# A new order of work around the long convolution of a hybrid trunk, and first loads that wait for tiles of x

**Profile.** The page is one execution under the profiler, slowest core; times in us unless marked ns, Lnnn a source line. Parts: engine busy times, 40 slices in busy tenths (PEclk is TensorE's granted clock), DMA queues, the critical chain, the costliest instruction groups (busy, mean ns, idle before and its releaser), DMA issues.

```text
span 4410.9 us, 69549 instructions; the slowest of 8 cores (4405.0 to 4410.9 us)
## 1 busy us (share of the span) xinstructions
PE 4169.2 (95%) x24576; PEld 2251.7 (51%) x24576; DVE 2406.0 (55%) x4392; ACT 1532.3 (35%) x2623; POOL 575.2 (13%) x574
## 2 busy tenths in 40 slices
PE   5889999999889999999988999999998799999998
PEld 2545555445454555545545555554554455555454
DVE  4675464554567455455456735545455672654545
ACT  4554112522455311242245531234234552123323
POOL 1620000000161000000026100000003500000000
PEclk9999999999999999999998999999999899999999
DMA  9214222324831232222663223223266222222224
GB/s 175 44 25 58 28 38 44 57 39 90 167 48 35 39 39 45 39 44 39 132 125 52 40 29 39 45 39 58 36 155 105 38 50 31 28 45 39 49 39 150
DMA packets 255299, 266.65 MB, mean 60 GB/s; under 512 B 10864, under 2 KB 247536, under 8 KB 254192
## 3 DMA queue, kind: packets, MB, share of 16 engines
q0 software_dynamic: 197120, 164.64, 26.6%
q1 hardware_dynamic: 57840, 97.56, 7.8%
HBM read 389.04 MB, written 46.66 MB: 99 GB/s over the span
## 4 chain that ended last, share of the span: by engine, by line
PE 77%; DVE 11%; issue 5%; ACT 4%; SPq 1%; DMA 1%; DVEq 0%; ACTq 0%
PE bank L557 68%; PE bank L639 5%; PE bank L584 2%; DVE S L1023 2%; DVE tmpD L984 1%; DVE tmpD L1012 1%; ACT stg L784 1%; DVE ab L943 1%; DVE mbuf L978 1%; ACT tmpA L758 1%; PE bank L672 1%; PE bank L697 1%; PE bank L597 1%; SPq L1348 1%; DVE mbuf L967 1%
## 5 line engine op out<-in xcount | busy, mean ns | idle before, releaser
L557 PE MATMUL bank<-xn,wring 128*128 128x424 bf16 (+2 forms) x15360 | 2871.6, 345 | 58.4 <-DVE tmpD L984 25.7
L557 PEld LDWEIGHTS bank<-xn,wring 128*128 128x128 bf16 x15360 | 1476.7, 99 | 1363.6 <-issue 122.9
L557 PE MATMUL bank<-S,wring 128*128 128x424 bf16 (+1 forms) x3520 | 705.3, 343 | 10.6 <-ACT tmpD L826 10.6
L842 ACT ACTIVATE tmpA<-bank,colh 128x424 f32<-128x424 f32 (+1 forms) x480 | 291.6, 612 | 986.2 <-PE bank L557 937.7
L1289 POOL DMA_DIRECT2D wring<-w_in x152 | 134.8, 890 | 2934.9 <-PE bank L557 2510.5
L557 PEld LDWEIGHTS bank<-S,wring 128*128 128x128 bf16 x3520 | 344.6, 98 | 297.2 <-issue 15.2
L1042 DVE SCALAR_TENSOR_TENSOR tmpA<-tmpA,bank 128x424 f32<-128x424 f32 (+1 forms) x320 | 190.2, 595 | 487.9 <-PE bank L557 485.1
L1038 DVE SCALAR_TENSOR_TENSOR mbuf<-tmpA,bank 128x424 bf16<-128x424 f32 (+1 forms) x160 | 94.7, 594 | 312.3 <-PE bank L557 311.6
L557 PE MATMUL bank<-mbuf,wring 128*128 128x424 bf16 (+1 forms) x1280 | 252.6, 342 | 0.0
L639 PE MATMUL bank<-wring,xn 128*128 128x512 bf16 (+1 forms) x1088 | 244.7, 379 | 0.0
L1152 DVE TENSOR_TENSOR ab<-bank,tmpA 128x424 bf16<-128x424 f32 (+1 forms) x160 | 93.4, 584 | 247.0 <-PE bank L557 219.9
(11 more groups left out here) (113 smaller groups left out, 3451.0 us busy)
## 6 DMA issues: line engine op xcount, KB each, us to landing
wring<-w_in POOLq DMA_DIRECT2D x56, 1024.0 KB, 11.1
wring<-w_in POOLq DMA_DIRECT2D x96, 512.0 KB, 10.1
xsc<-S SPq DMA_DIRECT2D x72, 212.0 KB, 9.8
S<-xsc SPq DMA_DIRECT2D x72, 212.0 KB, 8.9
S<-x SPq DMA_DIRECT2D x48, 212.0 KB, 14.4
nao<-sca SPq DMA_DIRECT2D x4, 2176.0 KB, 23.2
BiasB<-toep POOLq DMA_DIRECT2D x16, 512.0 KB, 12.8
squared<-toep POOLq DMA_DIRECT2D x16, 512.0 KB, 5.2
```

Source lines behind the costliest of these rows:

```text
L557: ins = mm(b[:, 0:n], lhsT=W[:, k, col0:col0 + 128], rhs=rhs[k], start=(k == 0), stop=(k == NCH - 1))
L842: act(out=g[:, 0:n], in_=banks[s][:, 0:n], func=AF.Tanh, bias=colh[:, l % 2, j, br:br + 1], scale=0.5).then_inc(A["gate"].sem, A["gate"].t ...
```

**Old kernel.**

| | before |
|---|---|
| time, median of 2 (lowest to highest) | 4738.02 us (4649.87 to 4826.18) |
| the profiled execution's own time | 4412.43 us |
| its span, slowest core | 4410.9 us |
| TensorE matmul busy | 4169.2 us (95%) |
| VectorE busy | 2406.0 us (55%) |
| ScalarE busy | 1532.3 us (35%) |
| GpSimd busy | 575.2 us (13%) |
| granted clock, mean of each core | 0.977 to 0.980 |

**Computes.**

```python
def mixer_layer(x, conv_a_past, conv_c_past, lw):
    xn = rms_norm(x, norm_g)
    h = einsum("bld,de->ble", xn, w_in)          # D = 1024, 13 * D columns
    a_val, a_gate, z_a, u, v, z_b, gb, gc, hc, z_c, gates = split(h)
    a = a_val * sigmoid(a_gate)                   # branch A
    a_conv, new_a = causal_dwconv(a, conv_a_past, w_conv_a)      # width 31
    p_a = (silu(layer_norm(a_conv + b_conv_a)) * silu(z_a)) @ w_proj_a
    vn = layer_norm(v)                            # branch B, chunks of 128
    p_b = (u * spatial_gate(vn, w_s, b_s) * silu(z_b)) @ w_proj_b
    c_conv, new_c = causal_dwconv(gc * hc, conv_c_past, w_conv_c)  # branch C, width 3
    p_c = (gb * c_conv * silu(z_c)) @ w_proj_c
    g = sigmoid(gates + b_gate)                   # three merge gates
    m = g[0] * p_a + g[1] * p_b + g[2] * p_c
    return x + m @ w_out, new_a, new_c, vn        # 4 layers, then a final rms_norm
```

**Patch.** Steps keep their arithmetic; what changes is the order of the list, the split of some steps, and the waits in front of the first loads. `tout` is split into the transpose (`tout`, VectorE) and ScalarE's two passes over it (`toa`). The transposes `tin` of blocks 0 and 1 come in pieces; each piece waits for the `spread` piece that read its part of the buffer. `conv` stands behind the third `glu` unit of a block in place of the second. The gates of the first projection run 5 units ahead in place of 3 for the first 16 units. Around the last chunk of branch B the two matmul groups of the first `ub` units stand before the last spatial products. In the last stage of a layer up to 5 squares are left open in places. In the program's first loads, weight blocks 1, 2 and 3 wait until tiles 15, 22 and 31 of x have landed, the states follow weight block 1 in place of 0, and the copy of old states to the output moves behind the layer norm of branch A.

```diff
@@ -260,41 +260,49 @@
                 nx = norms(ti + 2) if ti + 2 < 5 else iter(())
                 for c in range(2):
                     w.append(("glu", 0, c, ti))
+                    if c == 0:
+                        w.append(("tin", 0, 0, ti))
                     drip(NCH)
                     for _ in nx:
                         break
             finish()
-        w += [("oldstate", l), ("tin", l, 0, None)]
-        w += [("expand", l, 0, q) for q in range(4)]
         for c in range(2, NCH):
             for ti in TI:
                 w.append(("glu", l, c, ti))
+                if ti < 2 and c == 2:
+                    w += [("spread", l, 0, 2 * ti), ("spread", l, 0, 2 * ti + 1), ("expand", l, 0, 2 * ti), ("expand", l, 0, 2 * ti + 1)]
                 if ti == 0 and c > 2:
-                    w.append(("spread", l, c - 2, 3))
+                    w += [("expand", l, c - 2, 3), ("toa", l, c - 3, 2), ("spread", l, c - 2, 2)]
+                elif ti == 1 and c > 2:
+                    w += [("toa", l, c - 3, 3), ("spread", l, c - 2, 3), ("convs", l, c - 3)]
+                elif ti > 2:
+                    w += [("toa", l, c - 2, ti - 3), ("spread", l, c - 1, ti - 3)]
                 w.append(("tin", l, c, ti))
-                if ti == 0:
+                if ti == 0 and c > 2:
+                    w += [("tout", l, c - 3, 3), ("sred", l, c - 3, 1)]
+                elif ti == 1:
                     if c == 2:
-                        w += [("spread", l, 0, h) for h in range(4)] + [("tin", l, 1, None)]
-                    else:
-                        w += [("expand", l, c - 2, 3), ("convs", l, c - 3)]
-                elif ti == 1:
-                    w += [("sred", l, c - 2, 0), ("conv", l, c - 2), ("tout", l, c - 2, 0)]
-                else:
-                    w += [("spread", l, c - 1, ti - 2), ("tout", l, c - 2, ti - 1), ("expand", l, c - 1, ti - 2)]
-                    if ti == 3:
-                        w.append(("sred", l, c - 2, 1))
-        w += [("spread", l, 6, 3), ("expand", l, 6, 3), ("convs", l, 5), ("cu", l, 0, 0), ("sred", l, 6, 0), ("conv", l, 6)]
-        w += [("tout", l, 6, 0), ("expand", l, 7, 0), ("tout", l, 6, 1), ("cu", l, 0, 1), ("expand", l, 7, 1)]
-        w += [("spread", l, 7, 0), ("tout", l, 6, 2), ("spread", l, 7, 1), ("tout", l, 6, 3), ("expand", l, 7, 2), ("sred", l, 6, 1)]
-        w += [("cu", l, 0, 2), ("expand", l, 7, 3), ("spread", l, 7, 2), ("convs", l, 6), ("spread", l, 7, 3)]
-        w += [("ro", l, "ap"), ("ro", l, "as")]
-        w += [("sred", l, 7, 0), ("cu", l, 0, 3), ("conv", l, 7), ("tout", l, 7, 0), ("tout", l, 7, 1)]
-        w += [("sred", l, 7, 1), ("cu", l, 0, 4), ("tout", l, 7, 2), ("tout", l, 7, 3)]
-        w += [("convs", l, 7), ("cu", l, 1, 0)]
+                        w += [("tin", l, 1, 0), ("tin", l, 1, 1)]
+                    w.append(("sred", l, c - 2, 0))
+                elif ti == 2:
+                    w += [("conv", l, c - 2), ("tout", l, c - 2, 0), ("expand", l, c - 1, 0)]
+                    if c == 2:
+                        w += [("tin", l, 1, u) for u in (2, 3, 4)]
+                elif ti > 2:
+                    w += [("tout", l, c - 2, ti - 2), ("expand", l, c - 1, ti - 2)]
+        w += [("toa", l, 5, 2), ("spread", l, 6, 2), ("spread", l, 6, 3), ("expand", l, 6, 3), ("tout", l, 5, 3), ("sred", l, 5, 1)]
+        w += [("cu", l, 0, 0), ("toa", l, 5, 3), ("convs", l, 5), ("sred", l, 6, 0)]
+        w += [("conv", l, 6), ("tout", l, 6, 0), ("expand", l, 7, 0), ("tout", l, 6, 1)]
+        w += [("cu", l, 0, 1), ("toa", l, 6, 0), ("spread", l, 7, 0), ("toa", l, 6, 1), ("spread", l, 7, 1)]
+        w += [("expand", l, 7, 1), ("tout", l, 6, 2), ("expand", l, 7, 2), ("tout", l, 6, 3), ("sred", l, 6, 1)]
+        w += [("cu", l, 0, 2), ("spread", l, 7, 2), ("toa", l, 6, 2), ("spread", l, 7, 3), ("expand", l, 7, 3), ("sred", l, 7, 0)]
+        w += [("cu", l, 0, 3), ("toa", l, 6, 3), ("convs", l, 6)]
+        w += [("conv", l, 7), ("tout", l, 7, 0), ("tout", l, 7, 1), ("tout", l, 7, 2), ("toa", l, 7, 0), ("toa", l, 7, 1), ("tout", l, 7, 3)]
+        w += [("cu", l, 0, 4), ("toa", l, 7, 2), ("toa", l, 7, 3), ("sred", l, 7, 1), ("cu", l, 1, 0), ("convs", l, 7)]
         w += [("lns", l, ti) for ti in TI]
         w += [("lnl", l, ti) for ti in TI]
         w += [("lne", l, ti) for ti in TI]
-        w.append(("cu", l, 1, 1))
+        w += [("cu", l, 1, 1), ("ro", l, "ap"), ("ro", l, "as"), ("oldstate", l)]
         pend = None
         for c in range(NCH):
             for ti in TI:
@@ -310,11 +318,14 @@
 
         def proj(br, hook):
             units = [(j, ti) for j in range(NCH) for ti in TI]
-            for u in range(LA):
+            ahead = LA + 2 if br == 0 else LA
+            for u in range(ahead):
                 w.append(("gate", l, br) + units[u])
             for i, (j, ti) in enumerate(units):
-                if i + LA < len(units):
-                    w.append(("gate", l, br) + units[i + LA])
+                if ahead > LA and i >= NCH * 2:
+                    ahead -= 1
+                elif i + ahead < len(units):
+                    w.append(("gate", l, br) + units[i + ahead])
                 w.append(("pj", l, br, j, ti))
                 hook(j, ti)
 
@@ -358,7 +369,7 @@
         def glus(ti):
             if l + 1 < DEPTH:
                 finish(("xn", l + 1, ti, NCH - 1))
-                w.extend([("glu", l + 1, 0, ti), ("glu", l + 1, 1, ti)])
+                w.extend([("glu", l + 1, 0, ti), ("tin", l + 1, 0, ti), ("glu", l + 1, 1, ti)])
 
         for ti in TI:
             for j in range(NCH):
@@ -369,7 +380,7 @@
                         settle(len(late) - 1)
                 w.append(("out", l, ti, j))
                 square(l + 1, ti, j)
-                settle(3)
+                settle(5 if ti and j in (3, 4) else 3)
                 drip(4)
             if ti >= 2:
                 glus(ti - 2)
@@ -557,6 +568,13 @@
                 ins = mm(b[:, 0:n], lhsT=W[:, k, col0:col0 + 128], rhs=rhs[k], start=(k == 0), stop=(k == NCH - 1))
             ins.then_inc(psum_full.sem, psum_full.tick(key))
             wend[i] = key
+
+        def zbu(s):
+            _, l, c, ti = s
+            n = CSZ[ti]
+            rhs = [piece(xn3, kk, ti) for kk in range(NCH)]
+            group(("uz",) + s, ("zb", l, c // 4), (c % 4) * 128, n, rhs, (A["usilu"], s))
+            group(("uu",) + s, ("u", l, c // 4), (c % 4) * 128, n, rhs, (Dv["u1"], s))
 
         ring[0] = 7
         for s in work:
@@ -642,17 +660,17 @@
                     wend[wi] = s + (h,)
             elif k == "vb":
                 _, l, i = s
+                if i == NVB - 2:
+                    nb[0] = 4
+                    zbu(("ub", l, 0, 0))
                 spatial(pe, bank, l, i)
+                if i == NVB - 2:
+                    nb[0] = 0
+                    zbu(("ub", l, 0, 1))
+                    spatial(pe, bank, l, NVB - 1)
...
             elif k == "out":
                 _, l, ti, j = s
                 if ti == 0 and j == 0:
@@ -756,13 +774,13 @@
                 g = temp(s, (Dv["glu"], s))
                 a.wait_ge(psum_full, ("ga",) + s)
                 act(out=g[:, 0:n], in_=banks[("ga",) + s][:, 0:n], func=AF.Tanh, scale=0.5).then_inc(A["glu_gate"].sem, A["glu_gate"].tick(s))
-            elif k in ("tout", "convs"):
+            elif k in ("toa", "convs"):
                 l, c = s[1], s[2]
                 ti = 4 if k == "convs" else s[3]
...
-                if k == "tout":
+                if k == "toa":
                     a.wait_ge(Dv["tout"], (l, c, ti))
-                    src = tmpD[s][:, 0:n]
+                    src = tmpD[("tout", l, c, ti)][:, 0:n]
                 else:
                     a.wait_ge(Dv["sums"], (l, c))
                     src = accS[c % 2][:, 0:n]
@@ -955,15 +973,14 @@
             elif k == "tin":
                 _, l, c, ti = s
                 buf = ab[abn(l, "a", c)]
-                k0, k1 = (0, NB) if ti is None else (CUT[ti], CUT[ti + 1])
-                if k0 == 0:
-                    if c >= 2:
-                        v.wait_ge(A["spread"], (l, c - 2, 3))
-                    elif l:
-                        v.wait_ge(A["spread"], (l - 1, c + 6, 3))
-                        if c:
-                            v.wait_ge(psum_full, ("out", l - 1, 4, NCH - 1))
-                v.wait_ge(Dv["glu"], ("glu", l, c, 4 if ti is None else ti))
+                k0, k1 = CUT[ti], CUT[ti + 1]
+                if c >= 2:
+                    v.wait_ge(A["spread"], (l, c - 2, min(ti, 3)))
+                elif l:
+                    v.wait_ge(A["spread"], (l - 1, c + 6, 3))
+                    if c:
+                        v.wait_ge(psum_full, ("out", l - 1, 4, NCH - 1))
+                v.wait_ge(Dv["glu"], ("glu", l, c, ti))
                 ins = v.e.transpose(out=turn[c % 2][:, 32 * k0:32 * k1], in_=buf[:, AB0 + 32 * k0:AB0 + 32 * k1])
                 if k1 == NB:
```

(14 more changed lines are left out.)

**Estimate beforehand.** TensorE was taken to bound the kernel, busy 4169.2 of 4410.9 us. The terms summed to about 110 us off 4412, cut to about 2.1% for new waits, which on 4738 gave 4640 us, range 4540 to 4740.

**Outcome.** The edit saved 4.4% of the run time.

The kernel got faster by 4.4%: the ratio of its time to that of the kernel before is 0.956, with a 95% interval from 0.9543 to 0.9578. The executions that lie close together take 4219 to 4222 us after the change and 4413 to 4423 us before it; the medians over all executions (4221.91 and 4624.19 us) can't be compared, and the 4738.02 us that first stood for the kernel before can't either, since in many executions one die ran at a lower clock than the other, for either kernel.

A forecast was written before the change was run, and what follows sets the result against it.

The forecast's parts named there:

- the idle time in front of the convolution: Convolution stage: TensorE's 84.0 us of waits for the last expand of the Toeplitz block would shrink by 55 to 75 us.
- a period of 18 to 19 us: Convolution stage: VectorE, busy about 13 us in a period of 21.7 us, could follow one of 18 to 19 us.
- the clock: Around the convolution, granted clock 0.60 to 0.71: shorter idle gives perhaps 10 to 15 us back, as the short matmuls stay.
- the other edits: Waits of 25.7, 16.9, 11.8 and 10.6 us elsewhere: 20 to 25 us for all, since some only move.
- the first loads: Program start: holding back three weight blocks, the states and the old-state copy lets x land sooner, 10 to 15 us.
- The rival: All 32 convolutions: deferred outputs and transposes hold banks longer, 3 us more each, some 95 us, 4830 us; slower by over 2%: 0.06.
- new waits: Place not named: something of the 2.4% is given back in new waits, so about 2.1% is likeliest.

**Why the prediction was wrong.**

**The main cause.** The kernel got 191 us faster because TensorE no longer stands idle in front of the Toeplitz convolutions, and because the clock that this idle time cost came back as well. The waits for the expand fell from 84.0 to 8.1 us, all of TensorE's waits from 230.6 to 103.3 us, and the remaining 64 us are the same matmuls at a mean granted clock of 0.996 in place of 0.977 (the slowest core of each). Two parts of the new order carry it. With the convolution alone moved back by one unit of matmuls in the changed kernel, 92 us of the gain were lost again. With the convolution alone moved one unit later in the old kernel, 61 us were gained, and TensorE's wait for ScalarE's tanh of a unit grew from 6.4 to 43.4 us.

**Right: what is removed and how much of it.** The forecast said that the idle time in front of the convolution goes, 55 to 75 us of 84; 75.9 us went, just past the end. It also said that VectorE, busy about 13 us in a period, could follow a period of 18 to 19 us. It follows one of 16.2 us.

**Wrong: the clock, the step that failed.** The forecast gave 10 to 15 us for the granted clock, "no more, as the short matmuls stay", as if these matmuls themselves held it down. 64 us came. The short matmuls do not hold it down: in the changed kernel the same 64 take 2.10 us in place of 3.4, and the clock of the stage is 0.99 in place of 0.88. The old kernel with the wait filled by 14 useless matmuls in each of 24 convolutions shows it on its own: the clock of the stage rose to 0.98 and the kernel got 32 us faster in the executions that agree (24 us by the ratio, interval 11 to 38), with the operands no sooner there. The price of a wait can be read in the old kernel's trace, with 2.10 us for the convolution and 14.44 us for the 80 long matmuls as their times at full clock. Behind its 28 waits in front of a convolution, 86.1 us together, these two took 46 us more than that: 30 us in the short matmuls and 16 us in the long ones. Behind 22 of the 28 the excess is 1.2 to 1.9 us, whichever of the two bears it, so a wait of 3.1 us cost about 4.7. The other 18 us of the 64 lie elsewhere, among them 1.7 us in layer 1's sums for the layer norm, behind a wait of 6.4 us. The stretches of 5 us at hand before the change showed where it was, with a clock of 0.60 and 0.71 in those of the convolution and 1.00 in the one before it. The Trainium skill, page "TensorE: Matmul & The Clock Gate", section "HAM oscillation — how this bites in real kernels", describes the same pattern in another kernel: a wait before each group of matmuls lets the clock drop, and every group then starts slow. The traces here agree, with 3.4 us for a group that takes 2.10 us when nothing was waited for. That this step was the one that failed shows in the sum: with 64 in place of 10 to 15 us it would have come to some 160 us of the 191.

**Too low: the other edits.** They were given 20 to 25 us, since "some only move". Read from the waits they are worth more, though no run put these edits back one by one: the wait for the last transpose back fell from 25.7 to 5.1 us, that for ScalarE's copies of branch C from 16.9 to nothing, that of the last spatial products from 13.2 to 0.2 (3.7 us came up beside it), the squares of x after the start from 25.0 to 16.2 (62.4 less 37.4 before, 42.7 less 26.5 after), and the one at the first projection only from 10.6 to 7.7. Against them stand 22.4 us of new waits for VectorE in the short convolution, in the same units that waited 16.9 us for ScalarE before. So it was right that something is given back, but the net is about 36 us (40 with the smaller lines). The gates that run further ahead of the first projection show next to nothing: the stretch that holds them is 494.8 us in place of 494.6.

**About right: the first loads.** 10 to 15 us were forecast for the start. With the first loads and the old-state copy put back alone, the changed kernel takes 18 to 20 us more. Of this, 7.7 to 13.9 us lie in front of the first convolution, by core, and 3.3 to 7.9 us behind the first convolutions of the three later layers, where the copy of old states runs beside weight loads that land after 16.7 us in place of 7.2 (layer 1). The forecast had no term for that part.

**The rival did not come.** The strongest way to lose was that the deferred outputs hold banks longer, at 3 us in every convolution. In the changed kernel TensorE waits 9.8 us in all in front of the convolutions, 8.1 us of it for the expand, and not 3 us in each. A wait for banks behind ScalarE does appear, 43.4 us, when only the convolution is moved and the outputs are not deferred, so in this kernel deferring them seems to prevent such a wait and not to cause it.

The sum is then 76 us for the expand, 11 us for the waits at the start, some 40 us net for all other waits, and 64 us for the clock: 191 us. The forecast had 110 (2.5% of 4412, where it wrote 2.4%), and took a further part off for new waits, down to 2.1%; 4.4% came. Its 4640 us were reckoned from a time of 4738.02 us, and the changed kernel is measured at about 4220 us against 4413 to 4423 us, so most of the distance between 4640 and 4220 is that of the starting figure and not of the mechanism. As a share of 4738, the range from 4540 to 4740 us reaches from 4.2% faster to no change, which 4.4% just leaves.

**What to carry to other kernels.**

Price a repeated short idle of TensorE by its own length and by the clock behind it: compare the same matmuls behind the wait with their time in a stretch without one. Where a dependent step waits each time, moving it behind one more unit of independent matmuls can remove the wait (84.0 to 8.1 us here), but look at the queues of the engines that feed it, as results that then arrive in pairs can block the next step on another engine; defer their outputs too. At a start with the DMA engines full, hold back the transfers that are needed last, and keep a large copy that nothing waits for out of stretches in which weight loads are waited for.

**What the runs showed of the hardware that was not expected.**

Useless matmuls can make a kernel faster: 14 of them (2.67 us) in a wait of 3.3 to 3.7 us raised the granted clock of the stage from 0.88 to 0.98 and shortened the period from between 21.1 and 22.0 to between 19.6 and 20.0 us. In the run with the early convolution, 2.26 us of idle in front of the short matmuls were enough to see them take 3.16 to 3.43 in place of 2.10 us; with 0.66 to 1.47 us of idle behind the useless matmuls they took 2.10 us. The length of one wait does not settle it: with only the convolution one unit later, waits of 2.36 to 2.38 us were followed by 3.50, 2.10, 3.25 and 2.10 us in the four layers.

Where the short matmuls behind a wait lost less, the long ones behind them lost more. In layer 1 of the run with the early convolution, waits of 2.26 us were followed by 3.43, 3.16 and 2.93 us and then by 14.63, 14.93 and 15.20 us, 1.5 to 1.6 us too much in each case.
